# Side group of the large expert item: 32 tokens on four 128x32 tiles of 256 columns in place of 64 tokens on two 128x64 tiles

## Chip, cores and metric

One core of one Trainium2 chip runs the kernel. The metric is the device time of one execution in microseconds, the median of several runs. The profile is one execution, taken by the hardware profiler.

## What is computed

Two layers of a backbone over 256 latent and 256 context tokens of width 1024 (a recurrence and a convolution branch, then a channel mixer). The first layer's mixer is a dense SwiGLU. The second layer's mixer is the part that matters here: every latent token goes to two of eight experts, and the outputs are weighted and added.

```python
def moe_swiglu(h, w_router, w1, w3, w2):
    probs = jax.nn.softmax((h @ w_router).astype(jnp.float32), axis=-1)
    top_p, top_i = lax.top_k(probs, TOP_K)                  # TOP_K = 2 of N_EXPERTS = 8
    top_p = top_p / jnp.sum(top_p, axis=-1, keepdims=True)
    ...
    for e in range(N_EXPERTS):                              # w1, w3: 1024 x 2816, w2: 2816 x 1024
        y = y + comb[..., e:e + 1] * swiglu(h, w1[e], w3[e], w2[e])
    return y
```

`swiglu(h, w1, w3, w2)` is `(silu(h @ w1) * (h @ w3)) @ w2`. All is float32. How many tokens an expert gets depends on the data.

## The kernel before

**Items.** The expert stage works item by item. An item is one expert's weights (w1, w3, w2, some 34.6 MB) applied to up to `CAP` = 128 tokens, one per row of the matmul array's output. Item 0 is expert 0. The second item is the *large item*, the expert with most tokens among the others: it takes 128 tokens as any item does, and up to `SIDE` = 64 more, the *side group*. Then a loop (`Fori`) runs the six remaining experts, and one more item for each expert whose count is past its capacity (128, for the largest 128 + `SIDE`); the count `n_items` is computed by VectorE from the router's result. Tokens lie in HBM buffers `x_by_slot` and `y_by_slot`, `PITCH` = `CAP` + `SIDE` rows per item; their 128-row blocks (18 in each) are filled with zeros by SyncE's queue during the dense mixer, two fills per weight load.

**Weights.** Weights come in 35 units of up to 1 MB per item, by SyncE's queue, into seven buffers `raw`. ScalarE rounds each unit to `w_hi` (line 670), VectorE subtracts to get `w_lo` (line 1425), into five buffer pairs. The 128 main tokens are multiplied as three products of hi and lo parts (lines 1839 and 1855 in plain items, 1907 and 1951 in the large one).

**The side group.** Its products are not split: they are plain float32 matmuls on `raw` itself. The large item is worked off in six column blocks `c` of w1 and w3, five of 512 columns and a last one of 256. `big_up` handles two units (w1 and w3, 512 rows each): 24 matmuls of the main tokens per call, then the side matmuls (line 1913), in which two 128x64 tiles stand side by side: output partitions 0 to 63 hold the w1 product, 64 to 127 the w3 product, both in `bank` 1. Two calls of `big_up` make a column block. ScalarE then takes silu of the main and the side part (lines 946 and 947), VectorE multiplies (1475 and 1478), `big_g_tr` transposes both by matmul (1927), ScalarE and VectorE make `e_g_hi`, `e_g_lo` and `side_g`. `big_down` handles one w2 unit: first the side matmuls (line 1944), again two tiles, each with one half of the 1024 output columns, then the main ones (1951). Column block c's down units come after the up blocks of c + 1. In all there are 12 up blocks (2 of them 256 wide) and 11 down units.

**Into the large item and out of it.** In item 0, SyncE's queue loads the 128 main rows and the side rows (lines 556 and 558, the side rows in two halves of 512 columns), and TensorE transposes them (1875, 1890). At the end VectorE scales the side output by the gate (line 1510, two instructions of 64x512), SyncE's queue stores it (line 575, two stores) after the first seven loads of the loop's first item and ahead of the loop's own loads (line 523), and TensorE waits for VectorE's `side_out` and for the new `xe_lo` (line 1448) before the loop's first matmul. In a plain item, the transposes of line 1822 wait for products (1436) that stand in VectorE's order behind the split of the twelfth unit.

The order of the work on each engine is written out by hand: fixed positions such as `SILU_AT`, `ROUND_AT` and `ROWS_AT` say between which units the other steps stand.

Of the kernel before, what the change touches and what calls it, by code (L numbers as in the profile page):

```python
# [12 lines left out]
P = 128  # L13
# [44 lines left out]
SIDE = 64  # L58
# [89 lines left out]
def dit_kernel(nc, x, c, ctx, c_ctx, w_mod, b_mod, norm1_g, norm2_g, w_in, w_out,  # L148
# [98 lines left out]
    xes, _, _ = sb("side_rows", [P, 512], at=xT_at)  # L247
    xside, _, _ = sb("side_x", [P, 4, P], at=xT_at + 2048)
    gside, _, _ = sb("side_g", [P, 2, 4, SIDE], at=xT_at + 4096)
    ysd, _, _ = sb("side_y", [P, 512], at=xT_at + 6144)  # L250
# [198 lines left out]
    def big_tr(c, r):  # L449

        n = BW[c] // P
        if c == 5:
            src = bank[2 * r][:, 0:256].rearrange("p (k n) -> p k n", n=P)
        else:
            src = bank[B_T[r]][:, 0:n * P].rearrange("p (k n) -> p k n", n=P)
        return src if r == 0 else src[:, :, SIDE:P]

# [17 lines left out]
    with block:  # L475

        @block.sync
        def _(sp):
# [74 lines left out]
            for i in range(NR, EUNITS):  # L553
                if i == ROWS_AT:
                    sp.wait_ge(sem["x_tr2"], 2)
                    inc(sp.dma_start(xer[:, :], xs[ROW_0:ROW_0 + CAP, :]), "big_rows_in", 16)
                    for h in range(2):
                        inc(sp.dma_start(xes[SIDE * h:SIDE * h + SIDE, :], xs[ROW_0 + CAP:ROW_0 + PITCH, h * 512:(h + 1) * 512]),
                            "big_rows_in", 16)
# [13 lines left out]
            sp.wait_ge(sem["side_out"], 2)  # L573
            for h in range(2):
                inc(sp.dma_start(ys[ROW_0 + CAP:ROW_0 + PITCH, h * 512:(h + 1) * 512], ysd[SIDE * h:SIDE * h + SIDE, :]), "side_stored", 16)
# [23 lines left out]
        def _(pool):  # L599
# [60 lines left out]
            pool.wait_ge(sem["side_stored"], 32)  # L660
# [7 lines left out]
        def _(act):  # L668
# [265 lines left out]
            def big_x_round():  # L934
# [4 lines left out]
                inc(copy(xside[:, :, :], bank[B_SIDE][:, :].rearrange("p (k n) -> p k n", n=P)), "p_xe_hi")  # L939

            def big_silu(c):
# [5 lines left out]
                inc(nc.scalar.activation(esg[SIDE:P, 512:512 + w_], bank[B_SIDE][0:SIDE, 0:w_], ACT.Silu), "p_silu")  # L947

            def big_g_round(c):
                for r in range(2):  # L950
                    act.wait_ge(sem["p_tr"], 2 * c + r + 1)
                    inc(copy(big_g(gbH, c) if r == 0 else gside[:, c % 2, 0:BW[c] // P, :], big_tr(c, r)), "p_gH")
# [37 lines left out]
        def _(dve):  # L990
# [481 lines left out]
            def big_prod(c):  # L1472
# [4 lines left out]
                side = esg[SIDE:P, 512:512 + w_]  # L1477
                inc(V.tensor_tensor(side, side, bank[B_SIDE][SIDE:P, 0:w_], ALU.mult), "p_prod")
# [29 lines left out]
            for h in range(2):  # L1508
                rows_ = slice(SIDE * h, SIDE * h + SIDE)
                inc(V.tensor_tensor(ysd[rows_, :], bank[B_SIDE_Y][rows_, :], g2b[rows_, h * 512:(h + 1) * 512], ALU.mult), "side_out")  # L1510
# [530 lines left out]
```

## Time and profile before

| | us |
|---|---|
| median of 3 runs | 1763.9 (1762.84 to 1764.82) |
| the profiled execution, its own time | 1765.08 |
| its span in the profile | 1763.2 |
| granted TensorE clock, mean over the span | 0.955 |
| PE busy | 1605.9 (91%) |
| DVE busy | 1170.8 (66%) |
| ACT busy | 922.4 (52%) |

Engines: PE is TensorE's matmuls, PEld its weight loads, DVE VectorE, ACT ScalarE, POOL GpSimd, SP SyncE. Each of the 40 slices of the page is 44 us. A float32 matmul call of the program leaves two MATMUL records in the trace, and a row's "x16" counts records. A shape such as 128*64 is the tile of the array: 128 rows, 64 columns. In a timeline row, the second number runs from the start of the first record to the modelled end of the last; in the chain of waits it runs to the next piece.

### The profile page before, as it was taken

The numbers are of one execution on the slowest core, as the hardware profiler recorded it, in microseconds if no ns is written. First come the engines' busy times: TensorE is split into PE (matmuls) and PEld (weight loads), VectorE is DVE, ScalarE is ACT, GpSimd is POOL, SyncE is SP. The second block draws the span as 40 slices with busy tenths as digits, with TensorE's granted clock in tenths as the row PEclk, the third lists the DMA queues.
The fourth block names the chain that finished last, engine by engine and source line by source line (L and its number), as shares of the span: only waits on it lengthen the run. The fifth ranks groups of instructions, "written<-read, shape, count | busy, mean of one in ns | idle before, by whom it ended". The sixth has DMA issues, their size and how long they took to land.

```text
span 1763.2 us, 21106 instructions
## 1 busy us (share of the span) xinstructions
PE 1605.9 (91%) x8071; PEld 1248.8 (71%) x8071; DVE 1170.8 (66%) x1247; ACT 922.4 (52%) x859; POOL 88.2 (5%) x126
## 2 busy tenths in 40 slices
PE   5799959899999999687779999999999999999994
PEld 3555536788788887564668856578888888888883
DVE  1635455754646566546478955568989888898985
ACT  2425742521222123549357744466777777777773
POOL 4001100010010010010020000000000000000000
PEclk9799979899999999888879999999999999999997
DMA  9365655686345554331079955589999999999996
GB/s 337 117 202 185 195 177 149 182 273 207 120 143 191 191 179 155 92 105 38 1 274 401 356 207 200 202 299 406 409 382 383 382 378 386 367 402 362 393 355 243
DMA packets 223699, 441.97 MB, mean 251 GB/s; under 512 B 10664, under 2 KB 133488, under 8 KB 223632
## 3 DMA queue, kind: packets, MB, share of 16 engines
q1 hardware_dynamic: 218592, 426.71, 67.5%
q0 software_dynamic: 4992, 14.32, 2.9%
q8 instruction: 46, 0.75, 0.2%
q14 instruction: 21, 0.17, 0.0%
q10 hardware_dynamic: 48, 0.01, 0.0%
HBM read 412.76 MB, written 28.25 MB: 250 GB/s over the span
## 4 chain that ended last, share of the span: by engine, by line
PE 52%; issue 34%; ACT 5%; DVE 5%; DMA 2%; SPq 2%; POOL 0%; POOLq 0%; ACTq 0%; DVEq 0%
PE bank L1600 32%; PE bank L1839 4%; PE bank L1907 3%; PE bank L1913 2%; PE bank L1630 2%; PE bank L1951 2%; PE bank L1855 2%; PE bank L1590 1%; PE bank L1944 1%; PE bank L1613 1%; SPq L502 1%; SPq L508 1%; DVE rstd L1096 1%; ACT w_hi L670 1%; PE bank L1695 1%
## 5 line engine op out<-in xcount | busy, mean ns | idle before, releaser
L670 ACT ACTIVATE w_hi<-raw 128x2048 fp32r<-128x2048 f32 (+1 forms) x340 | 617.0, 1829 | 347.2 <-PE bank L1839 78.9
L1425 DVE TENSOR_TENSOR w_lo<-raw,w_hi 128x2048 fp32r<-128x2048 f32 (+2 forms) x282 | 604.4, 2167 | 117.9 <-ACT w_hi L670 117.8
L1600 PE MATMUL bank<-h_hi,w_hi 128*128 128x512 f32 (+1 forms) x736 | 288.0, 391 | 55.8 <-DVE h_lo L1113 37.3
L1600 PE MATMUL bank<-h_hi,w_lo 128*128 128x512 f32 (+1 forms) x736 | 277.9, 378 | 0.0
L1600 PE MATMUL bank<-h_lo,w_hi 128*128 128x512 f32 (+1 forms) x736 | 276.8, 376 | 0.0
L1040 DVE TENSOR_TENSOR w_lo<-raw,w_hi 128x2048 fp32r<-128x2048 f32 (+1 forms) x58 | 130.2, 2251 | 140.9 <-ACT w_hi L670 140.9
L1600 PEld LDWEIGHTS bank<-h_hi,w_hi 128*128 128x128 f32 x736 | 144.3, 196 | 93.1 <-issue 46.0
L1839 PE MATMUL bank<-w_hi,xe_hi 128*128 128x512 f32 (+1 forms) x672 | 200.0, 379 | 7.4 <-DVE xe_lo L1448 7.4
L1839 PE MATMUL bank<-w_hi,xe_lo 128*128 128x512 f32 (+1 forms) x672 | 196.3, 373 | 0.0
L1839 PE MATMUL bank<-w_lo,xe_hi 128*128 128x512 f32 (+1 forms) x672 | 196.2, 373 | 0.0
L1600 PEld LDWEIGHTS bank<-h_lo,w_hi 128*128 128x128 f32 x736 | 144.0, 196 | 27.2 <-issue 3.1
L1600 PEld LDWEIGHTS bank<-h_hi,w_lo 128*128 128x128 f32 x736 | 143.4, 195 | 25.2
L1839 PEld LDWEIGHTS bank<-w_hi,xe_hi 128*128 128x128 f32 x672 | 118.2, 189 | 29.0 <-DVE xe_lo L1448 7.6
L1839 PEld LDWEIGHTS bank<-w_lo,xe_hi 128*128 128x128 f32 x672 | 119.1, 189 | 23.4
L1839 PEld LDWEIGHTS bank<-w_hi,xe_lo 128*128 128x128 f32 x672 | 118.4, 188 | 22.9
L1024 DVE SCALAR_TENSOR_TENSOR mod_sums<-raw,silu_c,mod_sums 128x256 f32<-128x256 f32 x224 | 104.4, 503 | 4.0
L1855 PE MATMUL bank<-w_hi,e_g_hi 128*128 128x512 f32 x308 | 97.8, 398 | 0.0
L1855 PE MATMUL bank<-w_lo,e_g_hi 128*128 128x512 f32 x308 | 95.4, 391 | 0.0
L1855 PE MATMUL bank<-w_hi,e_g_lo 128*128 128x512 f32 x308 | 95.0, 390 | 0.0
L1321 DVE TENSOR_TENSOR g_prod<-silu_out,bank 128x512 f32<-128x512 f32 x22 | 15.1, 687 | 94.1 <-PE bank L1600 94.1
L670 ACT ACTIVATE g_hi<-g_prod 128x512 fp32r<-128x512 f32 x22 | 13.9, 632 | 118.4 <-DVE g_prod L1321 118.4
L1600 PE MATMUL bank<-g_hi,w_hi 128*128 128x512 f32 x176 | 70.2, 399 | 0.0
(267 smaller groups left out, 1835.2 us busy)
## 6 DMA issues: line engine op xcount, KB each, us to landing
raw<-in_moe_w SPq DMA_DIRECT2D x227, 1024.0 KB, 8.1
raw<-in_moe_w SPq DMA_DIRECT2D x56, 768.0 KB, 5.8
raw<-in_w_mod SPq DMA_DIRECT2D x40, 1024.0 KB, 6.1
raw<-in_ffn_w SPq DMA_DIRECT2D x30, 1024.0 KB, 5.3
raw<-in_w_in SPq DMA_DIRECT2D x16, 1024.0 KB, 6.8
x_by_slot<-zeros SPq DMA_DIRECT2D x18, 512.0 KB, 7.8
y_by_slot<-zeros SPq DMA_DIRECT2D x18, 512.0 KB, 7.9
first_mod<-in_w_mod SPq DMA_DIRECT2D x8, 1024.0 KB, 20.1
```

Source lines behind the costliest of these rows:

```text
L502: inc(sp.dma_start(iota[:, :], consts[:, K_IOTA:K_IOTA + CAP]), "router_in", 16)
L670: return nc.scalar.activation(dst, src, ACT.Copy, scale=scale)
L1024: ins = V.scalar_tensor_tensor(o_, w_, s_, o_, ALU.mult, ALU.add)
L1040: inc(V.tensor_tensor(wl[s][:, 0:n], raw_of(u)[:, 0:n], wh[s][:, 0:n].bitcast(F32), ALU.subtract), "lo_done")
L1425: inc(V.tensor_tensor(wl[s][:, 0:n], raw[i % NR][:, 0:n], wh[s][:, 0:n].bitcast(F32), ALU.subtract), "e_lo")
L1600: last = mm(dst, l_[:, w_], r_[:, k, sel], start=(n == 0), stop=(n == 3 * k_n - 1))
L1630: last = mm(dst, td[:, c_ % 2, q, g, :], src, start=(q == 0), stop=(q == QUADS - 1))
L1839: last = mm(bank[banks[h]][:, 0:n_], l_[:, k, :], r_[:, z * w_ + h * 512:z * w_ + h * 512 + n_], start=(k == 0 and n == 0), stop=(k == KD ...
L1855: last = mm(bank[B_Y[h]][:, :], l_[:, c % 2, b, :], r_[:, z * D + h * 512:z * D + h * 512 + 512], start=(i == E_AT["w2", 0, 0] and z == 0 ...
L1907: mm(bank[b_][:, 0:w_], x_[:, k, :], w1_[:, cols_], start=(k == 0 and n == 0), stop=(k == KD - 1 and n == 2))
L1913: last = mm(bank[B_SIDE][SIDE * h:SIDE * h + SIDE, 0:w_], xside[:, k % 4, half], raw[(i + h) % NR][:, cols_], start=(k == 0), stop=(k == K ...
L1951: out_ = mm(bank[B_Y[h]][:, :], l_[:, c % 2, 2 * q + z, :], r_[:, z * D + h * 512:z * D + h * 512 + 512], start=(first_ and z == 0 and n = ...
```

## The change

`SIDE` is 32. The four 32-partition groups of the array's output hold, in `big_up`, the left and the right half of the w1 columns and of the w3 columns of the unit; in `big_down`, four quarters of 256 output columns. Each matmul call of the side group moves half as many columns, and there are twice as many calls. Side rows are loaded and stored in four pieces of 32x256. The side part has half the columns, so silu, product, copy and the transposes of the side part do half the work each. `PITCH` falls from 192 to 160, the 128-row blocks of the two HBM buffers from 18 to 15 each, and the large item holds 160 tokens in place of 192.

```diff
-SIDE = 64
+SIDE = 32
...
     def big_tr(c, r):
-        n = BW[c] // P
-        if c == 5:
-            src = bank[2 * r][:, 0:256].rearrange("p (k n) -> p k n", n=P)
-        else:
-            src = bank[B_T[r]][:, 0:n * P].rearrange("p (k n) -> p k n", n=P)
-        return src if r == 0 else src[:, :, SIDE:P]
+        n = BW[c] // P // (r + 1)
+        b_ = bank[2 * r if c == 5 else B_T[r]]
+        src = b_[:, 0:n * P].rearrange("p (k n) -> p k n", n=P)
+        return src if r == 0 else src[:, :, 2 * SIDE:P]
...
@@ SyncE's queue: side rows in, side output out @@
-                    for h in range(2):
-                        inc(sp.dma_start(xes[SIDE * h:SIDE * h + SIDE, :], xs[ROW_0 + CAP:ROW_0 + PITCH, h * 512:(h + 1) * 512]),
+                    for h in range(4):
+                        inc(sp.dma_start(xes[SIDE * h:SIDE * h + SIDE, :], xs[ROW_0 + CAP:ROW_0 + PITCH, h * 256:(h + 1) * 256]),
...
-            sp.wait_ge(sem["side_out"], 2)
-            for h in range(2):
-                inc(sp.dma_start(ys[ROW_0 + CAP:ROW_0 + PITCH, h * 512:(h + 1) * 512], ysd[SIDE * h:SIDE * h + SIDE, :]), "side_stored", 16)
+            sp.wait_ge(sem["side_out"], 4)
+            for h in range(4):
+                inc(sp.dma_start(ys[ROW_0 + CAP:ROW_0 + PITCH, h * 256:(h + 1) * 256], ysd[SIDE * h:SIDE * h + SIDE, :]), "side_stored", 16)
...
@@ ScalarE @@
-                inc(nc.scalar.activation(esg[SIDE:P, 512:512 + w_], bank[B_SIDE][0:SIDE, 0:w_], ACT.Silu), "p_silu")
+                inc(nc.scalar.activation(esg[2 * SIDE:P, 512:512 + w_ // 2], bank[B_SIDE][0:2 * SIDE, 0:w_ // 2], ACT.Silu), "p_silu")
...
@@ VectorE @@
-                side = esg[SIDE:P, 512:512 + w_]
-                inc(V.tensor_tensor(side, side, bank[B_SIDE][SIDE:P, 0:w_], ALU.mult), "p_prod")
+                side = esg[2 * SIDE:P, 512:512 + w_ // 2]
+                inc(V.tensor_tensor(side, side, bank[B_SIDE][2 * SIDE:P, 0:w_ // 2], ALU.mult), "p_prod")
...
-            for h in range(2):
+            for h in range(4):
                 rows_ = slice(SIDE * h, SIDE * h + SIDE)
-                inc(V.tensor_tensor(ysd[rows_, :], bank[B_SIDE_Y][rows_, :], g2b[rows_, h * 512:(h + 1) * 512], ALU.mult), "side_out")
+                inc(V.tensor_tensor(ysd[rows_, :], bank[B_SIDE_Y][rows_, 0:256], g2b[rows_, h * 256:(h + 1) * 256], ALU.mult), "side_out")
...
@@ TensorE: side rows, up, transposes, down @@
-                    for k in range(4):
+                    for k in range(2):
                         last = nc.tensor.transpose(bank[B_SIDE][:, k * P:(k + 1) * P], xes[:, k * P:(k + 1) * P], ident)
...
-                    half = slice(k // 4 * SIDE, k // 4 * SIDE + SIDE)
-                    cols_ = slice(z * w_, (z + 1) * w_)
-                    for h in range(2):
-                        last = mm(bank[B_SIDE][SIDE * h:SIDE * h + SIDE, 0:w_], xside[:, k % 4, half], raw[(i + h) % NR][:, cols_],
-                                  start=(k == 0), stop=(k == KD - 1))
+                    x_side = xside[:, k % 2, k // 2 * SIDE:k // 2 * SIDE + SIDE]
+                    for h in range(4):
+                        w_raw = raw[(i + h // 2) % NR][:, z * w_ + h % 2 * (w_ // 2):z * w_ + (h % 2 + 1) * (w_ // 2)]
+                        last = mm(bank[B_SIDE][SIDE * h:SIDE * h + SIDE, 0:w_ // 2], x_side, w_raw, start=(k == 0), stop=(k == KD - 1))
...
-                    for k in range(n):
+                    for k in range(n // (r + 1)):
                         dst = bank[2 * r if c == 5 else B_T[r]][:, k * P:(k + 1) * P]
...
-                    for h in range(2):
-                        out_ = mm(bank[B_SIDE_Y][SIDE * h:SIDE * h + SIDE, :], gside[:, c % 2, 2 * q + z, :],
-                                  raw[i % NR][:, z * D + h * 512:z * D + h * 512 + 512], start=(first_ and z == 0), stop=(last_ and z == 1))
+                    b = 2 * q + z
+                    n_ = BW[c] // 256
+                    g_side = gside[:, c % 2, b % n_, b // n_ * SIDE:b // n_ * SIDE + SIDE]
+                    for h in range(4):
+                        out_ = mm(bank[B_SIDE_Y][SIDE * h:SIDE * h + SIDE, 0:256], g_side,
+                                  raw[i % NR][:, z * D + h * 256:z * D + h * 256 + 256], start=(first_ and z == 0), stop=(last_ and z == 1))
```

The instructions change at fixed places; the order around them stays. On TensorE, at the end of an up block (`side_x`, the side tokens' inputs, against `raw`) and the first down unit behind it (`side_g` against `raw`, then the main tokens' split products). Before:

```order
L1913 MATMUL bank<-raw_117,side_x 64x512
L1913 MATMUL bank<-raw_64,side_x 64x512
L1944 MATMUL bank<-raw_65,side_g 64x512 x4
L1951 MATMUL bank<-w_hi_118,e_g_hi 128x512 x2
L1951 MATMUL bank<-w_lo_119,e_g_hi 128x512 x2
L1951 MATMUL bank<-w_hi_118,e_g_lo 128x512 x2
```

And now:

```order
L1911 MATMUL bank<-raw_117,side_x 32x256 x2
L1911 MATMUL bank<-raw_64,side_x 32x256 x2
L1944 MATMUL bank<-raw_65,side_g 32x256 x8
L1951 MATMUL bank<-w_hi_118,e_g_hi 128x512 x2
L1951 MATMUL bank<-w_lo_119,e_g_hi 128x512 x2
L1951 MATMUL bank<-w_hi_118,e_g_lo 128x512 x2
```

Each call of 64x512 has become two of 32x256 (x counts calls here); 8 calls per full up block are 16, and 4 per down unit are 8. The main matmuls stand where they stood.

On SyncE's queue, at the end of the large item: the last two of the seven early loads of the loop's first item, the stores of the side output, and the loop's start. Before:

```order
L523 DMA raw_116<-in_moe_w 128x2x1024 [waits e_lo,e_used]
L523 DMA raw_117<-in_moe_w 128x2x1024 [waits e_lo,e_used]
L575 DMA y_by_slot<-side_y 64x512 [waits side_out]
L575 DMA y_by_slot<-side_y 64x512
L576 UNCONDITIONAL_BRANCH
```

And now:

```order
L521 DMA raw_116<-in_moe_w 128x2x1024 [waits e_lo,e_used]
L521 DMA raw_117<-in_moe_w 128x2x1024 [waits e_lo,e_used]
L573 DMA y_by_slot<-side_y 32x256 [waits side_out]
L573 DMA y_by_slot<-side_y 32x256 x3
L574 UNCONDITIONAL_BRANCH
```

Two more stores stand between the early loads and the loop's own.

## Rows read from the trace of the kernel before

**Rows 1.** The page, parts 1 and 2: PE's busy time; DMA share in 40 slices.

```profile
PE 1605.9 (91%) x8071; PEld 1248.8 (71%) x8071; DVE 1170.8 (66%) x1247; ACT 922.4 (52%) x859; POOL 88.2 (5%) x126
...
DMA  9365655686345554331079955589999999999996
```

**Rows 2.** Windows: large item, loop, two us before its end; length, busy, granted clock, DMA.

```profile
1012.00:1175.00 163.00, 160.09 (x755) 98.59 (x754) 87.59 (x59) 74.53 (x62) 0.00 (x0) 1.00 0.59 213
...
1181.00:1745.00 564.00, 557.93 (x2674) 465.75 (x2672) 495.00 (x302) 410.08 (x290) 0.48 (x1) 1.00 0.99 380
...
1172.00:1174.00 2.00, 2.00 (x10) 1.65 (x9) 1.94 (x4) 2.00 (x2) 0.00 (x0) 1.00 0.05 18
```

**Rows 3.** Chain that ended last, in the large item: start us, us, what.

```profile
1017.51 3.58 PE bank L1913 x16
...
1031.74 0.70 DVE e_silu L1478
...
1051.89 1.72 PE bank L1944 x8
...
1061.45 0.87 PE bank L1927 x8
1062.32 5.47 PE bank L1907 x24
...
1151.39 1.88 PE bank L1913 x16
...
1171.74 2.96 PE bank L1951 x12
```

**Rows 4.** Waits of PE, in the large item and in the loop: total us, times, longest.

```profile
PE bank L1927 <- DVE e_silu L1478: 2.1, 1, 2.1
...
PE bank L1822 <- DVE e_silu L1436: 1.2, 1, 1.2
```

**Rows 5.** Timeline of PE: start us, us, line, out<-in, tile, shape, records.

```profile
30.79 1.07 PE L1704 MATMUL bank<-first_mod,silu_c_cols 128*32 128x256 f32 x16 [2.62 <-DMA first_mod<-in_w_mod]
...
33.03 1.08 PE L1564 MATMUL bank<-shape_consts,param_rows 124*32 124x32 f32 x64
...
67.72 1.94 PE L1704 MATMUL bank<-raw,silu_c_cols 128*32 128x256 f32 x32
...
1017.45 3.65 PE L1913 MATMUL bank<-raw,side_x 128*64 128x512 f32 x16
...
1169.80 1.94 PE L1944 MATMUL bank<-raw,side_g 128*64 128x512 f32 x8 [0.76 <-DVE e_g_lo L1482]
```

**Rows 6.** Timeline of SyncE's queue at the end of the large item.

```profile
1153.46 21.63 SPq L523 DMA_DIRECT2D raw<-in_moe_w  x7
1175.14 1.17 SPq L575 DMA_DIRECT2D y_by_slot<-side_y  x2
1178.31 2.28 SPq L523 DMA_DIRECT2D raw<-in_moe_w  x4
```

**Rows 7.** Timeline of ACT, DVE and PE in the loop's first item.

```profile
1197.71 1.92 ACT L670 ACTIVATE w_hi<-raw 128x2048 fp32r<-128x2048 f32 x1 [1.88 <-DMA raw<-in_moe_w]
...
1199.66 2.29 DVE L1425 TENSOR_TENSOR w_lo<-raw,w_hi 128x2048 fp32r<-128x2048 f32 x1 [1.50 <-ACT w_hi L670]
1201.87 1.28 DVE L1436 TENSOR_TENSOR e_silu<-e_silu,bank 128x512 f32<-128x512 f32 x2
...
1203.27 0.65 PE L1822 MATMUL bank<-shape_consts,e_silu 128*128 128x128 f32 x4 [1.15 <-DVE e_silu L1436]
```

**Rows 8.** Timeline of DVE: splits in a cycle, narrow products, side output, next inputs.

```profile
1055.12 6.70 DVE L1425 TENSOR_TENSOR w_lo<-raw,w_hi 128x2048 fp32r<-128x2048 f32 x3 [1.14 <-ACT w_hi L670]
...
1160.18 0.42 DVE L1478 TENSOR_TENSOR e_silu<-e_silu,bank 64x256 f32<-64x256 f32 x1
...
1171.78 1.41 DVE L1510 TENSOR_TENSOR side_y<-bank,gate_rows 64x512 f32<-64x512 f32 x2 [2.08 <-PE bank L1944]
1173.22 1.29 DVE L1448 TENSOR_TENSOR xe_lo<-bank,xe_hi 128x512 fp32r<-128x512 f32 x2
```

More of the change, by code:

```diff
@@ L246, in dit_kernel @@
     ftok, _, _ = sb("f_tok", [P, 2, D], at=xT_at)
[L247 to L250, printed above, removed]
+    xes, _, _ = sb("side_rows", [P, 256], at=xT_at)
+    xside, _, _ = sb("side_x", [P, 2, P], at=xT_at + 2048)
+    gside, _, _ = sb("side_g", [P, 2, 2, 2 * SIDE], at=xT_at + 4096)
+    ysd, _, _ = sb("side_y", [P, 256], at=xT_at + 6144)
     xtok, _, _ = sb("x_tok", [P, 2, D], at=xT_at + 2 * D * 4)
@@ L659, in _ @@
             pool.wait_ge(sem["y_last"], 16)
-            pool.wait_ge(sem["side_stored"], 32)
+            pool.wait_ge(sem["side_stored"], 64)
             for t in range(2):
@@ L938, in big_x_round @@
                 act.wait_ge(sem["p_xtr"], 3)
-                inc(copy(xside[:, :, :], bank[B_SIDE][:, :].rearrange("p (k n) -> p k n", n=P)), "p_xe_hi")
+                inc(copy(xside[:, :, :], bank[B_SIDE][:, 0:2 * P].rearrange("p (k n) -> p k n", n=P)), "p_xe_hi")
             def big_silu(c):
@@ L951, in big_g_round @@
                     act.wait_ge(sem["p_tr"], 2 * c + r + 1)
-                    inc(copy(big_g(gbH, c) if r == 0 else gside[:, c % 2, 0:BW[c] // P, :], big_tr(c, r)), "p_gH")
+                    inc(copy(big_g(gbH, c) if r == 0 else gside[:, c % 2, 0:BW[c] // 256, :], big_tr(c, r)), "p_gH")
             def big_item():
@@ L1883, in big_rows @@
             def big_rows(g, r):
-                pe.wait_ge(sem["big_rows_in"], 3 * 16)
+                pe.wait_ge(sem["big_rows_in"], 5 * 16)
                 pe.wait_ge(sem["e_gL"], 5 + r)
@@ L1982, in _ @@
             big_item()
-            pe.wait_ge(sem["side_out"], 2)
+            pe.wait_ge(sem["side_out"], 4)
             pe.wait_ge(sem["items_done"], 2)
```

## The prediction

> **What bounds the kernel now.** I read the page first: the matmul engine is busy for 91% of the span, and the DMA row of the 40 slices drops to 5 in the slices that hold the large item and goes to 9 behind it [rows 1]. So there are two regimes, and the change acts in the first. The windows say it in numbers: from 1012 to 1175 us, the large item, PE is busy 160.09 of 163.00 us, DVE 87.59, ACT 74.53, the DMA engines 0.59 of the time; from 1181 to 1745 us, the six plain items of the loop, PE is busy 557.93 of 564.00 us with the DMA share at 0.99 [rows 2]. The granted clock is 1.00 in both, the 2.4 GHz level. Then the chain of waits: through the large item it is PE from group to group, with one other piece, at 1030 to 1032 us, where PE waits for the products of the first column block [rows 3]. The waits of PE give 2.1 us for that, and in the whole loop a single wait of 1.2 us [rows 4]. So time that PE saves in the large item should move the end, if nothing hands it back in the loop, where DMA has little room.
>
> **How a side group is priced.** A float32 matmul call leaves two MATMUL records. An up block of side tokens is now 8 calls on two tiles, 16 records of 512 columns, and takes 3.65 us by the timeline (3.58 in the chain); a down group is 4 calls, 8 records, 1.94 us by the timeline [rows 3, 5]. The new shape exists in this trace already: line 1704 runs float32 calls on four tiles of 128x32 with 256 moving columns. Thirty-two such records take 1.94 us and sixteen take 1.07 us [rows 5]. These are exactly the counts of a new up block (16 calls) and a new down group (8 calls). So I need no theory of how the tiles overlap; the row holds it.
>
> **The sum.**
> 1. Ten full up blocks: 3.65 - 1.94 = 1.71 us each, 17.1 us.
> 2. Eleven down groups: 1.94 - 1.07 = 0.87 us each, 9.6 us.
> 3. The two up blocks of the last column block (256 wide): now 16 records of 256 columns, 1.88 us in the chain [rows 3]; then 32 records of 128 columns, a shape the trace lacks. Upper end of its cost: 32 records of 256 columns, 1.94 us, no gain. Lower end: 64 records of 32 columns take 1.08 us [rows 5], so 32 take some 0.54 us. Between them stands the same column work in 16 records, 1.07 us, and I take that, since 32 records so far above the 32-column price are set by columns: gain 0.8 us each, 1.6 us; ends 0 and 2.7 us.
> 4. Transposes: six in place of eight for each of the five wide blocks; eight take 0.87 us in the chain [rows 3], so 0.11 each, 1.1 us. Behind the last block PE waits for DVE anyway, so nothing there. Two transposes fewer of the side rows in the item before: 0.2 us.
> 5. The exposed wait at the first column block ends with the side product, 0.70 us of 512 columns [rows 3]; at 256 columns the nearest row shows 0.42 [rows 8]. Gain 0.3 us.
> The gains are 17.1 + 9.6 + 1.6 + 1.1 + 0.2 + 0.3 = 29.9 us.
> 6. What is added: SP issues four stores of side rows in place of two, just ahead of the loop's first loads. Two take 1.17 us, and the next load is issued at 1178.31 us [rows 6]. It will go out 1.2 us later, relative to the loop's start. I do not cost that at nothing: the loop's start is the one place where PE hung on a load. The seventh to twelfth loads come back to back; ACT waits 1.88 us for one of them at 1197.71 us, DVE splits it until 1201.9, makes the products, and PE waits 1.15 us for those [rows 7], its only wait in the loop [rows 4]. A load train that starts 1.2 us later makes that wait 1.2 us longer. Ends: nothing, if the DMA engines had work left anyway, and 1.2 us. I take 1.1.
> 7. DVE scales the side output in four pieces of 32x256 in place of two of 64x512 (1.41 us); at 0.42 us each, by the 256-column row, that is 1.7, and the two xe_lo of 1.29 us that the loop's first matmul needs come behind them [rows 8]. Before, this ended at 1174.5 while PE worked to 1174.7 us [rows 3]; now it ends 0.3 us later against PE. Cost 0.1 us (ends 0 and 0.4).
> Net: 29.9 - 1.2 = 28.7 us.
>
> Costed at nothing, with their cover. The two added loads of side rows (1.2 us of SP) stand in the item before, behind four weight loads already queued; that item has no PE wait behind its start. Six of the 36 zero fills fall away in a stage where PE runs without a gap. DVE and ACT have the same weight splits in a shorter item: within a cycle the last split that the next up block needs is the first of the three at 1055.12 us, done by 1057.4, while that block began at 1062.3 [rows 3, 8]. PE gains 2 us on it between those points, so some 3 us of slack remain. DVE's 88 us fit in 133.
>
> One execution was profiled: span 1763.2 us, its own time 1765.1, while the three runs have a median of 1763.9. The changed kernel should show a span near 1734.5, and a median of 1763.9 - 28.7 = **1735.2 us**.
>
> **Rivals.**
> A. *The loads of the first plain item do not keep up.* The first of its seven loads goes out at 1153.46 us, 21.2 us ahead of the loop's first matmul [rows 6]; with the shorter tail that becomes 17.8. For: seven loads of 1 MB at the loop's 380 GB/s want some 19 us. Against: DMA is idle from 1172 to 1174 (share 0.05) [rows 2], since the last of the seven waits for the last down group however short the rest is. If all 3.4 us came back as waiting: 1738.6 us. Chance 0.12.
> B. *The number of records sets the price, not their columns.* Then 32 records cost 1.94 us at 128 columns too and item 3 gives nothing: 1736.8 us. The 64 records in 1.08 us [rows 5] speak against it. Chance 0.03. The Trainium skill (TensorE: Matmul & The Clock Gate, Part 1) states that with hardware decode off the sequencer spends about 62 ns on each MATMUL; by it an up block would cost 1.98 us, a down group 0.99 and each of the last two blocks 1.98, so items 1 to 3 would give 24.7 us in place of 28.3 and the time would be 1738.8 us. The trace speaks against it, with 1080 / 64 = 17 ns a record.
> C. *The change does not do what it says*: four tiles on one bank and one weight buffer run no more side by side than two do, and twice the calls of half the columns cost the same. Then items 1 to 3 fall, the rest is +1.6 - 1.2 us: 1763.5 us, no change. Line 1704 ran the same four-tile form on a single bank at the price above. Chance 0.02.
> D. *Slower: a seventh plain item.* The large item now takes 128 + 32 tokens of the largest expert in place of 128 + 64. From 161 tokens on, a further item is needed, and one costs 564 / 6 = 94 us [rows 2], so 1763.9 + 94 - 28.7 = 1829 us. The reference's router on its own inputs (seed 0) sends 20, 9, 49, 59, 82, 99, 136 and 58 tokens to the eight experts; 136 is below 160 (two other draws give 140 and 133). Chance 0.02.
>
> **How the numbers follow.** The forecast has 0.80, A 0.12, B 0.03, C 0.02, D 0.02, and 0.01 is left for gains beyond the bounds. The predicted time is the forecast's. Its own bounds are item 3 (1.1 us more gain, 1.6 less), items 6 and 7 (1.2 more, 0.4 less) and about 0.05 us for each of 21 groups: 1733 to 1737.5 us. Taking in most of A and all of B gives the range **1733.0 to 1739.0 us**. A measurement tells this kernel from no change at about 0.2%, 3.5 us: faster by more 0.96 (forecast, A, B, rest), within it 0.02 (C), slower 0.02 (D).
>
> **What would show it.** In the changed profile a full up block of side tokens, 32 records at 128*32 and 256 columns, takes 1.9 us, a down group 1.0, the last two up blocks 1.0 each; the stretch from the first matmul of the large item to the loop's first is some 133 us in place of 163; PE's one wait at the loop's first transposes grows from 1.2 to some 2.3 us; the loop is as long as before otherwise. The prediction is wrong if the groups keep 3.6 us (C), if the last two stay at 1.9 us (B), if PE shows new waits for splits within the large item or the first plain item (A), or if the loop runs seven times (D).

## The result, and the profile after

| | before | after |
|---|---|---|
| median, us | 1764.36 (1762.84 to 1765.64, 4 runs) | 1732.2 (1731.72 to 1734.14, 4 runs) |
| profiled execution, its own time | 1765.08 | 1732.17 |
| its span | 1763.2 | 1730.3 |
| granted TensorE clock, mean | 0.955 | 0.956 |

The ratio is 0.9816, interval 0.9802 to 0.9831: faster by 32.2 us, where 28.7 were forecast. 1732.2 lies 0.8 us below the range given (1733.0 to 1739.0). That little alone could be scatter, as runs of one kernel lie some 3 us apart. The direction and the main mechanism hold; the question is where another 3.5 us come from.

The page of the kernel after, parts 1 and 2, PE and the DMA row of the 40 slices, answers to [rows 1]:

```profile
PE 1575.6 (91%) x8338; PEld 1244.8 (72%) x8338; DVE 1169.7 (68%) x1249; ACT 920.7 (53%) x859; POOL 88.3 (5%) x126
...
DMA  9375664594444656242048968699999999999996
```

PE has 30.3 us less to do and has as large a share of the span as before; DVE and ACT do the same work. PE is still the bound. The large item begins at 1011.91 us of the span before and at 1010.02 us after. The chain of waits from there, kernel after (start us, us, what):

```profile
1015.62 1.86 PE bank L1911 x32
1017.48 5.66 PE bank L1905 x24
1023.15 1.91 PE bank L1911 x32
...
1025.08 0.61 ACT e_silu L944
...
1025.71 0.69 DVE e_silu L1473
...
1026.43 0.44 DVE e_silu L1476
...
1026.91 0.88 PE bank L1924 x6
1027.78 5.47 PE bank L1905 x24
...
1042.64 0.86 PE bank L1944 x16
1043.51 2.99 PE bank L1951 x12
1046.49 1.00 PE bank L1944 x16
...
1050.49 0.66 PE bank L1924 x6
...
1124.10 1.01 PE bank L1911 x32
```

Against [rows 3]: an up block of the side group (line 1911, 1913 before) is 32 records in 1.86 us in place of 16 in 3.58; a down group 16 records in 0.86 or 1.00 us in place of 8 in 1.72 (1.87 in its other form); an up block of the last column block 1.01 us in place of 1.88; the transposes, six for eight, 0.66 us for 0.87. The main matmuls (5.47 and 5.66 us for 24, 2.99 for 12) are what they were. From the large item's first matmul to the loop's first it is 133.4 us, where it was 162.7.

All waits of PE from the large item to the end of the loop, kernel after (total us, times, longest), beside [rows 4]:

```profile
PE bank L1924 <- DVE e_silu L1476: 1.9, 1, 1.9
PE bank L1944 <- DVE e_g_lo L1480: 0.9, 1, 0.9
PE bank L1837 <- DVE xe_lo L1446: 0.3, 1, 0.3
```

The wait at the loop's first transposes, 1.2 us before and forecast to grow to 2.3, is not there at all. A new one of 0.3 us stands at the loop's first matmul. SyncE's queue at that place, beside [rows 6]:

```profile
1125.31 18.18 SPq L521 DMA_DIRECT2D raw<-in_moe_w  x7
1143.54 1.85 SPq L573 DMA_DIRECT2D y_by_slot<-side_y  x4
1147.02 2.81 SPq L521 DMA_DIRECT2D raw<-in_moe_w  x4
```

Four stores of 32 rows take 1.85 us, 0.46 each, where two of 64 rows took 1.17, 0.58 each. The loop's first matmul is at 1143.43 us, so the next load goes out 3.59 us behind it; before, 1178.31 - 1174.65 = 3.66 us. The twelfth unit of the loop's first item, the one that the loop's first transposes hang on, reaches ACT at 1164.66 us, 21.23 behind the loop's start, where it was 23.06 [rows 7]:

```profile
1164.66 1.92 ACT L668 ACTIVATE w_hi<-raw 128x2048 fp32r<-128x2048 f32 x1 [1.89 <-DMA raw<-in_moe_w]
```

And DVE's work at the end of the large item, beside [rows 8]:

```profile
1140.20 1.77 DVE L1508 TENSOR_TENSOR side_y<-bank,gate_rows 32x256 f32<-32x256 f32 x4 [1.23 <-PE bank L1944]
1142.00 1.29 DVE L1446 TENSOR_TENSOR xe_lo<-bank,xe_hi 128x512 fp32r<-128x512 f32 x2
```

**The 32.9 us between the two spans, by stretch.** Item 0 starts at 915.57 before and 913.81 after: 1.76 us. Item 0 itself 0.13. The large item to the end of its last down matmul 29.7. The gap ahead of the loop's first matmul -0.38 (PE went on without one before, now it waits 0.3). From there to the end, 588.55 against 586.87: 1.68. So the large item, which the sum was mostly about, came out to a tenth, and 3.4 us came from the loop and from stages that the change doesn't touch.

### The profile page after: what moved, and what is told of

Same layout as the page of the kernel before. It is cut to its first block, busy times and chain, and to the rows that moved or that the text cites. A ratio compares the mean times of both kernels' runs of the same rounds, so it can differ in the third digit from the quotient of the medians.

```text
span 1730.3 us, 21640 instructions
## 1 busy us (share of the span) xinstructions
PE 1575.6 (91%) x8338; PEld 1244.8 (72%) x8338; DVE 1169.7 (68%) x1249; ACT 920.7 (53%) x859; POOL 88.3 (5%) x126
## 4 chain that ended last, share of the span: by engine, by line
PE 51%; issue 35%; ACT 5%; DVE 5%; SPq 2%; DMA 2%; POOL 0%; POOLq 0%; ACTq 0%; DVEq 0%
PE bank L1598 32%; PE bank L1837 4%; PE bank L1905 4%; PE bank L1628 2%; PE bank L1951 2%; PE bank L1853 2%; PE bank L1588 1%; PE bank L1911 1%; PE bank L1611 1%; SPq L500 1%; SPq L506 1%; DVE rstd L1094 1%; ACT w_hi L668 1%; PE bank L1693 1%; ACT h L736 1%
```

## Experiments

Two questions: is the price of the groups what the sum took it for, and are the other 3.4 us an effect of the change. Below, *the stretch* is from the large item's first matmul to the loop's first, and *the rest* from there to the end of the span. The expectations give the large item only to its last down matmul: 162.6 us before and 132.9 after, 0.1 and 0.5 us less than the stretch.

### The same two kernels again

after_again and after_third are the kernel after, before_again and before_third the kernel before, unedited.

> The changed kernel, unchanged, profiled and timed a second time. Theory 1 (chance ahead of the large item): item 0 starts anywhere from 912 to 916 us (913.81 us in the first profile). Theory 2 (the change): at 913.8 us within 0.3 us. Both: the large item takes 132.9 us within 0.2, and the time is 1732 us. If PE has no wait in the loop's first item again, the vanished wait belongs to the change; if a wait of about 1 us is back, it was chance too.

> The kernel before, unchanged, profiled a second time. The gain was 3.5 us above the forecast (1764.4 to 1732.2), and by the two traces it splits into 1.9 us ahead of the large item, 29.7 us in it, and 1.3 us behind it. Theory 1 (the part ahead of the large item is chance: TensorE's granted clock happened to be low at 704 to 708 us of one execution and not of the other): this profile differs from the first one by up to 2 us at the start of item 0 (915.57 us in the first), with no change in the code. Theory 2 (that part belongs to the change): item 0 starts at 915.6 us within 0.3 us again. Both theories: the large item takes 162.6 us, and the ratio is 1.000 within 0.002.

> The changed kernel unedited. Theory W (the clock falls behind a wait of 1.97 us or more and not behind 1.90): large item 132.9 us once more. Without it: 134.5 us in part of the executions. For the loop's first transposes: no wait, as in four of five profiles with its stores and loads, or 1.4 us as in the fifth.

> The kernel before unedited. Large item 162.6 or 164.3 us (its wait is 2.1 us: three of five profiles had the fall), wait at the loop's first transposes 1.0 to 1.2 us.

after_again: 1733.0 us (5 runs, 1731.27 to 1738.71), ratio 0.9826 [0.981, 0.9841]; stretch 133.4 us. before_again: 1764.81, ratio 0.9996 [0.9987, 1.0006]; but its stretch is **164.4 us**, 1.6 longer than in the first profile of the same kernel. after_third: 1734.18 us (one run), stretch 133.4. before_third: 1766.39 us (one run), stretch 164.3. Both expectations for the kernel before had 162.6 us as possible; before_again's had nothing else, and missed. The 1.6 us are one place; the chain of before_again:

```profile
1030.63 0.70 DVE e_silu L1478
...
1031.37 1.97 PE bank L1927 x8
1033.34 6.22 PE bank L1907 x24
```

Behind PE's wait of 2.14 us at the first column block the eight transposes take 1.97 us and the next 24 matmuls 6.22, where the first profile had 1.09 and 5.47. The windows of two us behind that wait, in before_again (columns as in [rows 2]; the third from the end is the granted clock):

```profile
1031.40:1033.40 2.00, 2.00 (x9) 2.00 (x10) 0.94 (x1) 1.64 (x3) 0.00 (x0) 0.50 0.98 397
```

and at the same place in the first profile of the kernel before:

```profile
1032.50:1034.50 2.00, 2.00 (x13) 1.83 (x14) 0.93 (x1) 2.00 (x4) 0.00 (x0) 1.00 0.99 410
```

The clock fell from 2.4 to 1.2 GHz in one execution and not in the other. In six profiles with this wait it fell in four (before_again, before_third and two below). Item 0 starts at 914.49, 915.90, 913.85 and 915.99 us in the four profiles of this section, and the waits of PE at the loop's first transposes are 1.0, 1.0, none and none. So theory 1 of the first two expectations holds: where item 0 starts differs by 1 to 2 us with no change in the code.

### The price of a group: down part on two tiles

```diff
-                    for h in range(4):
-                        out_ = mm(bank[B_SIDE_Y][SIDE * h:SIDE * h + SIDE, 0:256], g_side,
-                                  raw[i % NR][:, z * D + h * 256:z * D + h * 256 + 256], ...)
+                    for h in range(2):
+                        out_ = mm(bank[B_SIDE_Y][SIDE * h:SIDE * h + SIDE, :], g_side,
+                                  raw[i % NR][:, z * D + h * 512:z * D + h * 512 + 512], ...)
```

down_two_tiles is the kernel after with this, and two side outputs and stores of 32x512 to match. The same columns go through two tiles of 128x32, 512 each.

> The changed kernel with the down part of the side group on two 128x32 tiles of 512 columns in place of four of 256, 32 tokens still; two of the four 32-column strips stay unused there. Theory (the gain comes from four tiles working side by side, each for half as long): a down group takes 1.72 to 1.87 us in the chain again in place of 0.86 to 1.00, eleven of them cost 9.5 us, so the time is 1732.2 + 9.5 = 1741.7 us. Rival (the gain comes from fewer tokens, that is from the narrower 32-column tiles alone): a down group stays at 0.9 to 1.0 us and the time at 1732 us.

Measured: 1741.55 us (1741.05 to 1742.52), ratio 0.9867 [0.9852, 0.9882]. Its chain in the large item:

```profile
1042.10 1.86 PE bank L1911 x32
1043.96 1.70 PE bank L1944 x8
1045.66 2.99 PE bank L1951 x12
1048.65 1.84 PE bank L1944 x8
1050.49 2.99 PE bank L1951 x12
```

The down groups are back at 1.70 and 1.84 us, with tiles of the new width and half the calls, and the stretch is 142.2 us, 8.8 longer: eleven groups at 0.84 are 9.2, less 0.4, since the loop's first matmul no longer waits. So what pays in the down part is four tiles at a time, each with half the columns; the narrower tile alone gains nothing. The up part wasn't run on two tiles; its rows show the same price per record.

### The wait at the loop's first transposes

Four kernels change the side stores alone. The two late ones issue them behind the loop; before_four_stores issues four of 64x256, the same bytes; before_half_bytes stores the first 32 of the 64 side rows and leaves the others out.

```diff
@@ before_late_store, after_late_store: SyncE's queue @@
-            sp.wait_ge(sem["side_out"], 2)
-            for h in range(2):
-                inc(sp.dma_start(ys[...], ysd[...]), "side_stored", 16)
...
+            sp.wait_ge(sem["side_out"], 2)
+            for h in range(2):
+                inc(sp.dma_start(ys[...], ysd[...]), "side_stored", 16)
             sp.wait_ge(sem["y_dve"], n_items * 2 + 4)
@@ before_four_stores @@
             for h in range(2):
-                inc(sp.dma_start(ys[..., h * 512:(h + 1) * 512], ysd[SIDE * h:SIDE * h + SIDE, :]), "side_stored", 16)
+                for j in range(2):
+                    inc(sp.dma_start(ys[..., h * 512 + j * 256:h * 512 + (j + 1) * 256],
+                                     ysd[SIDE * h:SIDE * h + SIDE, j * 256:(j + 1) * 256]), "side_stored", 16)
@@ before_half_bytes @@
-                inc(sp.dma_start(ys[ROW_0 + CAP:ROW_0 + PITCH, h * 512:(h + 1) * 512], ysd[SIDE * h:SIDE * h + SIDE, :]), "side_stored", 16)
+                inc(sp.dma_start(ys[ROW_0 + CAP:ROW_0 + CAP + 32, h * 512:(h + 1) * 512], ysd[SIDE * h:SIDE * h + 32, :]), "side_stored", 16)
```

> The kernel before, with the two stores of the side output moved behind the loop. The prediction's step (a store ahead of the loop's first loads delays the whole train of loads and so PE's one wait in the loop): the loop's loads are issued 1.2 us earlier against the loop's first matmul, PE's wait of 1.15 us falls to 0, and the time falls by 1.1 us. Rival (the order and interleaving of the loads sets that wait, not when the train starts): the loads are issued 1.2 us earlier and the wait stays within 0.4 us of 1.15 us.

> The kernel before, with its side output of 64 x 1024 stored by four DMAs of 64 x 256 in place of two of 64 x 512, the same bytes. The prediction's step (two more stores cost 1.2 us of SyncE's queue and as much at PE's wait): the loop's first load is issued 1.2 us later against the loop's first matmul and PE's wait grows from 1.15 to 2.3 us, the time by 1.1 us. Rival (in the changed kernel the stores were issued in 0.42 us each in place of 0.58 because each moves fewer rows or bytes, so their number costs little): the four take under 1.9 us and the load is issued under 0.7 us later. Second rival (the wait hangs on how the loads interleave): the wait moves by less than half of what the issue moves, or the other way.

> The kernel before, its two side stores cut to the first 32 of the 64 side rows (32 x 512 each): 8 of the 64 rows hold a token with these inputs, so the output is the same. Same number of stores as before, half the bytes, which is what the changed kernel moves. Theory bytes and rows (the DMA engines were at 0.81 and 0.47 busy for two us with almost nothing moved while the stores ran, and fewer rows free them sooner): the twelfth unit of the loop's first item reaches ScalarE up to 1.8 us earlier against the loop's first matmul (23.06 us now, 21.23 us in the changed kernel), PE's wait of 1.15 us vanishes, time down by 1.1 us. Rival (the shorter large item left the early loads in another order, and that moved the twelfth unit): it arrives at 23 us within 0.4 us and the wait stays.

> The changed kernel with its four stores of the side output moved behind the loop. If the stores ahead of the loop's loads cost time at all, the loads are issued 1.8 us earlier; but PE has no wait in the loop left to lose, so every theory that knows only PE's waits says no change within 1 us (0.3 us at most, the wait for xe_lo at the loop's start, stays). If the time falls by more than 1.5 us, some cost of the stores was missed.

The issue of the stores in before_four_stores, in SyncE's queue:

```profile
1175.56 2.44 SPq L576 DMA_DIRECT2D y_by_slot<-side_y  x4
1179.69 3.71 SPq L523 DMA_DIRECT2D raw<-in_moe_w  x4
```

and in before_half_bytes:

```profile
1176.71 0.92 SPq L575 DMA_DIRECT2D y_by_slot<-side_y  x2
1179.37 3.12 SPq L523 DMA_DIRECT2D raw<-in_moe_w  x4
```

So a store of 64 rows costs the queue 0.58 to 0.61 us and one of 32 rows 0.46. With times counted from the loop's first matmul:

| kernel | first load of the loop issued | twelfth unit at ACT | PE's wait | median, us |
|---|---|---|---|---|
| before (before_again, before_third) | 3.66 (3.49, 3.49) | 23.06 (22.96, 22.87) | 1.15 (1.0, 1.0) | 1764.36 |
| before_four_stores | 4.63 | 23.80 | 1.9 | 1765.63, ratio 1.0001 [0.9991, 1.001] |
| before_half_bytes | 3.16 | 22.17 | 0.3 | 1765.22, ratio 0.9998 [0.9989, 1.0007] |
| before_late_store | 2.05 | 21.84 | none | 1763.88, ratio 0.9993 [0.9984, 1.0002] |
| after (after_again, after_third) | 3.59 (3.62, 3.60) | 21.23 (21.66, 21.36) | none | 1732.2 |
| after_late_store | 1.67 | 20.37 | none | 1732.07, ratio 0.9815 [0.9802, 0.9828] |

The medians tell none of the edits from its parent; the traces do. The wait is what the unit's arrival exceeds 21.9 us by, in every row. Two more stores of full size raise it by 0.7 to 0.9 us, and without stores there it is gone: the mechanism that step 6 named is real. But the change doesn't add two such stores. It makes four of half the rows and half the bytes. They take 0.7 us more of the queue than the two did, but the first one goes out 0.4 us sooner against the loop's first matmul (0.11 us behind it for 0.49), which now waits for `xe_lo`, and the queue spends 0.2 to 0.4 us less between the last store and the next load. So the issue time comes out even (3.59 for 3.66).

That leaves the arrival itself, 1.8 us earlier for the same issue time. In before_half_bytes it is 0.7 to 0.9 us earlier, but there the loop's first load goes out 0.3 to 0.5 us earlier too, which it doesn't in the kernel after: smaller stores alone account for some 0.4. The two late kernels show that the stores aren't the whole of it. With none of them ahead of the loop's loads, the unit arrives at 21.84 from the kernel before and at 20.37 from the kernel after, 1.5 us sooner for loads issued 0.4 us sooner. What differs there stands ahead of the stores, the seven early loads against a shorter item; on those there is no experiment, and two profiles can differ by chance too. It isn't the same in each execution either: among seven profiles with the stores and loads of the kernel after, six have the unit at 21.07 to 21.66 and no wait, and one (after_two_products, below) has it at 23.30 and a wait of 1.4 us.

after_late_store has a longer wait at another place. PE's wait ahead of the last down group:

```profile
1138.70 1.07 PE L1944 MATMUL bank<-raw,side_g 128*32 128x256 f32 x16 [1.45 <-DVE e_g_lo L1480]
```

and what DVE does ahead of it in that kernel:

```profile
1135.85 2.29 DVE L1423 TENSOR_TENSOR w_lo<-raw,w_hi 128x2048 fp32r<-128x2048 f32 x1 [0.26 <-ACT w_hi L668]
1138.17 0.42 DVE L1480 TENSOR_TENSOR e_g_lo<-bank,e_g_hi 128x256 fp32r<-128x256 f32 x1
```

`e_g_lo` stands in DVE's order behind the split of the loop's second unit, and that unit's load ends just late enough for it: ACT waited 0.63 us for it. The wait is 0.5 us longer than the 0.9 of the kernel after, and in after_36_fills (next) it is 1.1. It stands ahead of the place where the stores were, so it isn't an effect of moving them. This is rival A's mechanism, the early loads against a shorter item, at a size of 0 to 0.5 us.

### The zero fills

```diff
-SLOT_ROWS = -(-(ROW_0 + (ITEMS + 2) * PITCH) // P) * P
+SLOT_ROWS = 18 * P
```

after_36_fills has the 36 fills of the kernel before.

> The changed kernel with its two HBM buffers kept at 18 blocks of 128 rows, so 36 zero fills in place of 30. The prediction costed the six fills at nothing: the ratio to the changed kernel is 1.000, and item 0 starts within the spread of the other profiles. Rival (the fills delay weight loads in the dense mixer or behind it, and their absence gave part of the 1.9 us ahead of the large item): item 0 starts 1 to 2 us later than in the changed kernel.

Measured: 1735.31 us (1731.48 to 1738.38, 4 runs), ratio 0.9837 [0.9822, 0.9852]; the profiled execution had 1731.48 and started item 0 at 913.28 us, earlier than the kernel after did (913.81). The median is 3 us above the kernel after's, but the two intervals overlap, and item 0 starts within the spread of the other profiles. Nothing here speaks for a cost of the six fills; with four runs of each, one of 1 or 2 us isn't excluded by the times.

### Why the clock fell before and not after

Theory W: it falls, in part of the executions, behind a wait of some 2 us and more, and the change brought the wait from 2.14 to 1.90. Rival V: what PE did ahead of the wait (two wide tiles against four narrow ones) decides. Four kernels change the length of the wait and keep the rest. The two short ones leave a part of the first column block's side product out; PE's work is the same.

```diff
@@ after_two_products (4 in after_four_products): VectorE, big_prod @@
-                side = esg[2 * SIDE:P, 512:512 + w_ // 2]
-                inc(V.tensor_tensor(side, side, bank[B_SIDE][2 * SIDE:P, 0:w_ // 2], ALU.mult), "p_prod")
+                m = 2 if c == 0 else 1
+                n_ = w_ // 2 // m
+                for j in range(m):
+                    side = esg[2 * SIDE:P, 512 + j * n_:512 + (j + 1) * n_]
+                    last_ = V.tensor_tensor(side, side, bank[B_SIDE][2 * SIDE:P, j * n_:(j + 1) * n_], ALU.mult)
+                inc(last_, "p_prod")
@@ before_short_wait (128 in before_shorter_wait) @@
-                side = esg[SIDE:P, 512:512 + w_]
-                inc(V.tensor_tensor(side, side, bank[B_SIDE][SIDE:P, 0:w_], ALU.mult), "p_prod")
+                n_ = 256 if c == 0 else w_
+                side = esg[SIDE:P, 512:512 + n_]
+                inc(V.tensor_tensor(side, side, bank[B_SIDE][SIDE:P, 0:n_], ALU.mult), "p_prod")
```

> The changed kernel, with the side product of the first column block made in two instructions of 64x128 in place of one of 64x256. PE's wait ahead of the first transposes should be some 2.1 us, as in the kernel before, in place of 1.9. Theory W (a wait of 2.1 us or more there lets the granted clock fall in part of the executions): it may fall here, and then the six transposes take 1.4 us or more in place of 0.88 and the large item is 1.2 to 1.9 us longer than its 132.9 plus the longer wait, 134.3 to 135.1 us; if it does not fall, 133.1. Rival V (the fall comes from what PE did ahead of the wait, 128x64 tiles of 512 columns): never here, 133.1 us.

> The same with four instructions of 64x64: the wait should be 2.4 to 2.7 us. Theory W: the clock falls, the large item takes 134.9 to 135.7 us. Rival V: the clock stays at 1.00, the large item takes 132.9 plus 0.5 to 0.8 us, 133.4 to 133.7.

> The kernel before, with the side product of the first column block made over 256 of its 512 columns (the other half is left as silu made it). PE's wait there should be some 1.87 us in place of 2.14. Theory W: the clock stays, the eight transposes take 1.09 us and the large item 162.6 - 0.3 = 162.3 us. Rival V: in part of the executions the clock falls as in the kernel before, the transposes take 1.9 us or more, and the large item takes 163.9 us.

> The same over 128 columns: the wait should be some 1.75 us. Theory W: the clock stays, large item 162.2 us. Rival V: in part of the executions it falls, 163.8 us. Both short ones without a fall would speak for W; one with a fall refutes it.

The chain of after_four_products, where the wait is 2.12 us:

```profile
1026.34 0.66 DVE e_silu L1479 x4
...
1027.05 1.50 PE bank L1928 x6
1028.55 6.49 PE bank L1909 x24
```

and of before_shorter_wait, where it is 1.74 us:

```profile
1028.86 0.30 DVE e_silu L1479
...
1029.20 1.09 PE bank L1928 x8
1030.30 5.47 PE bank L1908 x24
```

The kernel after now shows what only the kernel before had shown: six transposes in 1.50 us in place of 0.88, and 24 matmuls in 6.49. By length of the wait, all profiles of the study:

| wait, us | kernels | profiles with the fall |
|---|---|---|
| 2.14 | before and its kin | 4 of 6 |
| 2.12, 1.97 | after_four_products, after_two_products | 2 of 2 |
| 1.90 | after and its kin | 0 of 6 |
| 1.88, 1.74 | before_short_wait, before_shorter_wait | 0 of 2 |
| 1.44 | after_split_wait | 0 of 1 |

The stretch took 135.2 and 135.3 us in the two with a longer wait, 1.8 and 1.9 above after's (0.1 and 0.2 of it the longer wait), and 162.5 and 162.3 in the two with a shorter one. Each of the four was run once: 1738.39, 1733.8, 1764.5 and 1761.1 us, in the order of the expectations, which tells nothing beside the scatter. V is refuted: the fall came with the narrow tiles too, once the wait was longer. W stands as a tendency; with one or two profiles for a length it is no sharp limit, and four of six at 2.14 shows that length alone doesn't decide. What else does was not tested.

The two longer waits came out shorter than expected (1.97 for 2.1, 2.12 for 2.4 to 2.7), as two products of 64x128 take 0.50 us together and four of 64x64 0.65. The stretches came out as W had them all the same.

### A version with an even shorter wait

```diff
@@ after_split_wait: TensorE, big_g_tr @@
-                pe.wait_ge(sem["p_prod"], 2 * c + 2)
+                pe.wait_ge(sem["p_prod"], 2 * c + 1)
...
                 for r in range(2):
+                    if r:
+                        pe.wait_ge(sem["p_prod"], 2 * c + 2)
                     for k in range(n // (r + 1)):
```

The main transposes wait for the main product alone, and the side product lies beside them.

> The changed kernel, in which PE waits for the main product alone ahead of the main transposes of a column block, and for the side product ahead of the two side transposes behind them. The side product of 0.42 us then lies beside the four main transposes. Of the wait of 1.9 us at the first column block 1.5 us should be left, the clock stays at 1.00 there, and the large item should be 132.9 - 0.4 = 132.5 us, or 132.1 if the same piece goes out of the chain behind the last up block too. The median should be 0.4 to 0.8 us below the changed kernel's, which the spans of stretches can show and the median cannot.

```profile
1025.33 0.70 DVE e_silu L1473
...
1026.07 0.89 PE bank L1926 x6
1026.96 5.49 PE bank L1905 x24
```

In this chain the side product is gone and the transposes follow the main one. The stretch is 133.0 us for 133.4, the 0.4 us expected at the first column block and none behind the last. The median is 1734.56 us (1731.38 to 1736.39, 5 runs), ratio 0.9836 [0.9823, 0.985]; the 0.4 to 0.8 us that the expectation took off don't show in it, and it is not to be told from the kernel after. The profiled span of 1729.6 us is 0.7 below the first profile of after, of which 0.4 is the edit. No version was found that a measurement separates from the kernel after.

## Why the prediction was right, and where it was wrong

- **The bound, and steps 1 to 5.** These held. The forecast for them was 29.7 us (29.9 with the 0.2 of the item before), and the item lost 29.7. Up blocks 3.58 to 1.86, down groups 1.72 to 0.86, transposes 0.87 to 0.66, exposed wait 2.14 to 1.90 (0.24 for 0.3). down_two_tiles shows for the down part that the gain is that of four tiles side by side. Taking the price from line 1704's rows, with the same shape and the same number of records, was what made this exact.
- **Step 3 and rival B.** The shape that the trace lacked was put at 1.07 us between ends of 0.54 and 1.94, and took 1.01. That is 32 ns a record. The Trainium skill (TensorE: Matmul & The Clock Gate, Part 1) states about 62 ns per MATMUL for a sequencer with hardware decode off; by it these blocks would take 1.98 us, an estimate. The trace doesn't agree, with 1.01 us, and the measurement decides. The prediction's sum by that price was also wrong: put into items 1 to 3 with the prediction's own costs before, it gives 26.9 us and a time of 1736.6 us, an estimate like the price, not 24.7 and 1738.8.
- **Step 6 is the step that failed**, in size and in sign. It put two more stores at 1.2 us of SyncE's queue and the wait at the loop's first transposes at 2.3 us. The working took 0.58 us a store from stores of 64 rows and multiplied by two, though each store had become one of half the rows and half the bytes. The four take 1.85 us, 0.7 more, the loop's first load goes out at the same distance, and the wait was 0, not 2.3. The step put 1.1 us on the time; by the means below, the part behind the loop's first matmul became 0.9 us shorter instead. Smaller stores explain some 0.4 us of the earlier arrival; for the rest, seen in six of seven profiles, the late kernels point at what stands ahead of the stores, and its cause stays open. The lower end of the step was "nothing": a gain was left out of its bounds.
- **The range.** It was also narrower than its own terms. The bounds named for it (1.1, 1.2 and 1.05 us more gain) add up to 3.35 us, which gives 1731.9 us as the lower end, and the measured 1732.2 lies inside that. The 1733 given took some of that off, and the text gives no reason.
- **Step 7.** Sized at 0.1 with an end at 0.4; it was 0.4. DVE starts when the last side matmul is done, as before, and its four pieces take 1.77 us as forecast (1.7). But `xe_lo` then ends at 1143.29 us and PE's last down group at 1143.10, and PE goes on only at 1143.43: DVE's work sticks out by 0.2 us where the sum had 0.1, and the sum left out the 0.14 us from DVE's end to PE's next start.
- **A term that the sum lacked: the granted clock.** The windows read ahead of the prediction showed 1.00 throughout the large item, in one execution. Four of six profiles of the kernel before and its kin lose 1.6 us there, and none of six of the kernel after does. By these shares the change gains 1 us more over many executions in the large item than a comparison of the first two profiles shows.
- **The stages ahead.** The 1.76 us between the starts of item 0 are chance for the greater part. Over all profiles item 0 starts between 912.79 and 916.28 us in eight with the kernel before's code up to there, and between 912.94 and 916.61 in nine with the kernel after's (one of them with 36 fills). Their means are 915.10 and 914.34. Most of the scatter is there by 90 us, ahead of anything that the change touches (the first zero fill goes out at 218.2 us): the matmuls that start at 89.56 us in the first profile of before start between 86.94 and 90.38 us in the seventeen profiles, and item 0 starts 825.3 to 826.4 us behind them in each. At that place the means already differ by 0.63 us (89.25 and 88.63), so 0.1 of the 0.76 us is left for what comes behind it.
- **Rivals.** C and D fell with the first profile (no group at 3.6 us, a loop of the same length). A's mechanism showed in after_late_store and after_36_fills at up to 0.5 us, not at 3.4. What the prediction held against A, that the DMA engines are idle ahead of the loop whatever the item's length, didn't come true. In the same two us ahead of the loop's first matmul that had a share of 0.05 in [rows 2], the kernel after has 0.94:

```profile
1140.78:1142.78 2.00, 2.00 (x11) 1.55 (x9) 1.91 (x5) 2.00 (x2) 0.00 (x0) 1.00 0.94 381
```

  All the same, the early loads cost PE no more than the up to 0.5 us above.
- **The sum once more, by means over the profiles.** The stretch 163.81 (six) to 133.46 (the four of kernel after, after_again, after_36_fills and after_third): 30.35. The rest 587.99 (the five with the stores of the kernel before) to 587.07 (the seven with those of the kernel after): 0.92. Item 0 0.14, stages ahead 0.76. Together 32.2 us, as much as the difference of the medians. Against the forecast of 28.7 that is 0.75 more in the stretch (1.1 from the clock, 0.3 less for step 7), 2.0 more in the rest (step 6), and 0.7 ahead.

## What to carry to other kernels

Look for a row with the very shape and the very number of records of the new group before reasoning about tiles: steps 1 and 2 gave 26.7 us by such a row, and 26.7 were measured. When a change splits a transfer, price the piece by a row of its own number of partitions and bytes, and let the bounds run to a gain as well. Add the bounds of all terms before a range is written down. And where PE waits about two us ahead of dense work, read that place in more than one execution: a quarter of a microsecond less waiting can be worth another 1.6 in some executions.

## What the runs showed of the hardware

Behind a wait of PE of 1.97 to 2.14 us the granted clock went to 0.50, the 1.2 GHz level, for about 3 us in six of eight profiles; behind waits of 1.44 to 1.90 at the same place in none of nine. The level in after_four_products behind its wait:

```profile
1027.10:1029.10 2.00, 2.00 (x8) 1.90 (x9) 1.14 (x1) 1.77 (x4) 0.00 (x0) 0.51 0.95 387
```

Float32 on column tiles: per record of 512 columns 215 to 234 ns with two tiles of 128x64 and 213 to 230 with two of 128x32; per record of 256 columns on four tiles of 128x32, 54 to 63 ns; of 128 columns, 32 ns. For each column that is 0.42 to 0.46 ns with two tiles in use and 0.21 to 0.25 with four.

A store from 32 partitions (256 or 512 columns) took 0.42 to 0.46 us in SyncE's queue, one from 64 partitions (256 or 512 columns) 0.53 to 0.60. With the gap to the next one that is 0.46, and 0.58 to 0.61.
